# Twenty chunks of the modulation product in the recurrence's program instead of fourteen there and six in the first MLP's loop

### Which function is being tuned?

```python
mod = (jax.nn.silu(c) @ ada_w[l] + ada_b[l])[:, None, :]
sh1, sc1, g1, sh2, sc2, g2 = jnp.split(mod, 6, axis=-1)
h = rms_norm(x, norm_g[l, 0]) * (1 + sc1) + sh1
m, ... = even_mixer(h, ...)  # or odd_mixer
x = x + g1 * rms_norm(m, norm_g[l, 1])
h = rms_norm(x, norm_g[l, 2]) * (1 + sc2) + sh2
x = x + g2 * rms_norm(mlp(h, mlp_w1[l], mlp_w2[l]), norm_g[l, 3])
```

### What was edited?

All twenty chunks that setup leaves (eight of layer 0, twelve of layer 1) are done in the recurrence. Burst b is now issued after dense chunk d = 2b + 1, so there is one per two dense chunks, 40 in all, in chunks 1 to 79. The copy comes after the eviction of chunk d with d % 4 = 3, the turn and the addition after chunk d with d % 4 = 0. SyncE's loads are placed by a formula: with tile n's weights go those bursts b whose predecessor runs in tile n - 2. All seven sets of coefficients are made at the end of the recurrence. The MLP loop of trunk0 loses its loads, bursts, copy, turn, addition, the clearing of a bank and its semaphores. Loops of SyncE and ScalarE that had a first or last group written out for it become one loop.

```diff
@@ trunk @@
-        with_mod = not final
-        CH0 = 5
-        if with_mod:
-            wa = sb("ada_w", [P, 2, 4 * P])
-            mod_rows = sb("mod_rows", [P, 4 * P])
...
-            load_group(0)
-            with sp.Fori(1, G - 1) as g:
-                load_group(g, with_mod)
-            load_group(G - 1)
+            with sp.Fori(0, G) as g:
+                load_group(g)
...
             with pe.Fori(1, G - 1) as g:
                 for c in range(NC3):
-                    hidden_phase(g, c, False, lambda s: modulation(g, c, s))
+                    hidden_phase(g, c)
                 for c in range(NC3):
-                    down_phase(g, c, lambda s: modulation(g, 3 + c, s))
+                    down_phase(g, c)
...
-            with act.Fori(1, G - 1) as g:
+            with act.Fori(1, G) as g:
                 for u in range(4):
                     high_weights_of_group(g, u)
                 rest_of_group(g)
-                if with_mod:
-                    act.wait_ge(s_am, g * 4 + 1)
-                    act.activation(mod_rows[:, :], PS[:, 6, :], ACT.Copy).then_inc(s_ar, 1)
-            for u in range(4):
-                high_weights_of_group(G - 1, u)
-            rest_of_group(G - 1)
@@ recurrence @@
-    CHUNKS = [(0, c) for c in range(4, 12)] + [(1, c) for c in range(6)]
+    CHUNKS = [(0, c) for c in range(4, 12)] + [(1, c) for c in range(12)]
...
-                if 0 <= n - 2 < BURSTS:
-                    modulation(n - 2)
+                for b in range(BURSTS):
+                    if max(0, (2 * b - 1) // 3) == n - 2:
+                        modulation(b)
...
-                    if n % 2 == 0 and c == 0 and 2 <= n <= BURSTS:
-                        mod_turn(n // 2 - 1)
+                    d = NC3 * n + c
+                    if d % 4 == 0 and 1 <= d // 4 <= NCH:
+                        mod_turn(d // 4 - 1)
...
-                    if c == 1 and n < BURSTS:
-                        mod_burst(n)
-            mod_turn(NCH - 1)
+                    if d % 2 == 1 and d // 2 < BURSTS:
+                        mod_burst(d // 2)
...
-                    if c == NC3 - 1 and n % 2 == 1 and n < BURSTS:
-                        mod_copy(n // 2)
+                    d = NC3 * n + c
+                    if d % 4 == 3 and d // 4 < NCH:
+                        mod_copy(d // 4)
...
-                for l, g, m_at, plus in ((0, 1, 2, 0.0), (0, 2, 4, 1.0), (0, 3, 5, 0.0), (1, 0, 1, 1.0)):
+                for l, g, m_at, plus in ((0, 1, 2, 0.0), (0, 2, 4, 1.0), (0, 3, 5, 0.0), (1, 0, 1, 1.0), (1, 1, 2, 0.0),
+                                         (1, 2, 4, 1.0), (1, 3, 5, 0.0)):
...
-                    if n % 2 == 0 and c == 0 and 2 <= n <= BURSTS:
-                        mod_add(n // 2 - 1)
+                    d = NC3 * n + c
+                    if d % 4 == 0 and 1 <= d // 4 <= NCH:
+                        mod_add(d // 4 - 1)
...
-            mod_add(NCH - 1)
             coefs()
@@ odd_mixer @@
-            coefs()
```

More of the change, by code:

```diff
@@ L686, in trunk @@
             ready = lambda i: min(NC3, -(-(i + 1) * P // CW))
-        with_mod = not final
-        CH0 = 5
-        if with_mod:
-            wa = sb("ada_w", [P, 2, 4 * P])
-            mod_rows = sb("mod_rows", [P, 4 * P])
-            s_wa, s_am, s_ar, s_at, s_as, s_az = (sem(n) for n in (
-                "ada_w_in", "mod_mm", "mod_rows_out", "mod_turned", "mod_added", "mod_bank_zeroed"))
-            ada_v = core.ada_w[l + 1].rearrange("(k p) f -> p k f", p=P)
         freed_g = [9, 10, 11, 12, 30, 32, 34, 36]
@@ L706, in load_tile, with load_group @@
                              w.rearrange("(k p) f -> p k f", p=P)[:, :, at:at + P]).then_inc(s_raw[u % 2], 16)
[L708 to L713, removed]
+            def load_group(g):
                 for u in range(8):
[L715 to L718, removed]
                     sp.wait_ge(s_lo, g * 8 + (8 + u - 1))
@@ L891, in down_phase @@
                         step(f)
[L893 to L906, removed]
-                q.then_inc(s_at, 1)
-            def modulation(g, phase, s):
-                if not with_mod:
-                    return
-                if phase in (1, 2, 3, 4) and s == 7:
-                    mod_burst(g, phase - 1)
-                if phase == 5 and s == 4:
-                    mod_turn(g)
-            if with_mod:
-                pe.sem_inc(s_am, 1)
             for c in range(NC3):
@@ L1286, in _ @@
                     down(0, c, f, True)
-            if with_mod:
-                dve.memset(PS[:, 6, :], 0.0).then_inc(s_az, 1)
-                dve.sem_inc(s_as, 1)
             with dve.Fori(1, G - 1) as g:
@@ L2493, in odd_mixer @@
             "conv_mm", "conv_out", "window_sum", "window_mean", "pooled", "pool_mm", "pool_out"))
-        s_mu, s_muc, s_c, s_sq, s_sa, s_ss, s_rt, s_r, s_bc, s_y, s_o, s_mod = (sem(n) for n in (
+        s_mu, s_muc, s_c, s_sq, s_sa, s_ss, s_rt, s_r, s_bc, s_y, s_o = (sem(n) for n in (
             "mean_mm", "mean_out", "centred", "sq_out", "squares_added", "sumsq", "root_out", "rstd_out", "rstd_spread",
-            "normed", "conv_half_out", "coef_step"))
+            "normed", "conv_half_out"))
         PS = core.PS
@@ L2662, in glu @@
                 dve.tensor_copy(gx[:, :, CHI:], samples(A_[:, k, :])).then_inc(s_G, 1)
-            def coefs():
-                n = 0
-                for g, m_at, plus in ((1, 2, 0.0), (2, 4, 1.0), (3, 5, 0.0)):
-                    ng = core.vec[:, (4 + g) * KT:(4 + g + 1) * KT].unsqueeze(2).to_broadcast([P, KT, SEG])
-                    to = core.coef[:, 1, g].rearrange("p (k c) -> p k c", c=SEGP)[:, :, 0:SEG]
-                    mod = core.mod[:, 1, :].rearrange("p (f c) -> p f c", c=SEGP)[:, m_at * KT:(m_at + 1) * KT, 0:SEG]
-                    dve.tensor_scalar(to, mod, plus, None, ALU.add).then_inc(s_mod, 1)
-                    n += 1
-                    dve.wait_ge(s_mod, n)
-                    dve.tensor_tensor(to, to, ng, ALU.mult)
             dve.memset(G[:, :, 0:CHI], 0.0)
```

14 lines of the change are left out of this document (removed).

### What does the profiler show before the change?

The page is one execution under the profiler, slowest core; times in us unless marked ns, Lnnn a source line. Parts: engine busy times, 40 slices in busy tenths (PEclk is TensorE's granted clock), DMA queues, the critical chain, the costliest instruction groups (busy, mean ns, idle before and its releaser), DMA issues. The chain is left out here.

```text
span 3363.4 us, 44363 instructions
## 1 busy us (share of the span) xinstructions
PE 3034.1 (90%) x18088; PEld 2696.1 (80%) x18088; DVE 1192.5 (35%) x1924; ACT 973.4 (29%) x1418; POOL 550.2 (16%) x328
## 2 busy tenths in 40 slices
PE   5799999888876797999999999798697999999997
PEld 3788999733343697999999998793597999999997
DVE  4155651266522154222222226304335222222225
ACT  2233342266632232211112213211433112212221
POOL 1211011011112211211212212110121122212220
PEclk7899999899988898999999999898798999999998
DMA  5322223200065421112212114106221111111112
GB/s 224 113 83 89 78 82 100 81 11 1 5 209 163 125 77 50 51 57 69 75 50 68 57 44 135 47 15 154 91 62 59 35 50 50 44 31 50 50 46 99
DMA packets 240220, 250.38 MB, mean 74 GB/s; under 512 B 9203, under 2 KB 196007, under 8 KB 239813
## 3 DMA queue, kind: packets, MB, share of 16 engines
q1 hardware_dynamic: 224949, 216.90, 21.2%
q0 software_dynamic: 5120, 16.78, 1.6%
q10 hardware_dynamic: 10016, 14.80, 1.2%
HBM read 207.82 MB, written 29.99 MB: 71 GB/s over the span
## 5 line engine op out<-in xcount | busy, mean ns | idle before, releaser
L616 PE MATMUL PS<-trunk_x_hi,trunk_w_hi 128*128 128x364 f32 x2208 | 740.6, 335 | 95.0 <-POOL trunk_w_lo L763 37.6
L617 PE MATMUL PS<-trunk_x_lo,trunk_w_hi 128*128 128x364 f32 x2208 | 737.0, 334 | 0.0
L618 PE MATMUL PS<-trunk_x_hi,trunk_w_lo 128*128 128x364 f32 x2208 | 735.3, 333 | 0.0
L771 POOL TENSOR_TENSOR trunk_w_lo<-trunk_w_raw,trunk_w_hi 128x1024 fp32r<-128x1024 f32 x128 | 306.9, 2398 | 1354.2 <-ACT trunk_w_hi L979 1263.8
L616 PE MATMUL PS<-hidden,trunk_w_hi 128*128 128x364 f32 x1536 | 509.7, 332 | 0.0
L616 PEld LDWEIGHTS PS<-trunk_x_hi,trunk_w_hi 128*128 128x128 f32 x2208 | 423.9, 192 | 102.7 <-POOL trunk_w_lo L763 38.6
L617 PE MATMUL PS<-hidden,trunk_w_hi 128*128 128x364 f32 x1536 | 505.1, 329 | 0.0
L618 PE MATMUL PS<-hidden,trunk_w_lo 128*128 128x364 f32 x1536 | 504.8, 329 | 0.0
L617 PEld LDWEIGHTS PS<-trunk_x_lo,trunk_w_hi 128*128 128x128 f32 x2208 | 424.3, 192 | 0.0
L618 PEld LDWEIGHTS PS<-trunk_x_hi,trunk_w_lo 128*128 128x128 f32 x2208 | 423.5, 192 | 0.0
L1236 DVE TENSOR_TENSOR M<-M,PS 128x364 f32<-128x364 f32 x336 | 178.3, 532 | 465.2 <-PE PS L618 465.1
(11 more groups left out here) (368 smaller groups left out, 3479.7 us busy)
## 6 DMA issues: line engine op xcount, KB each, us to landing
trunk_w_raw<-mlp_w SPq DMA_DIRECT2D x128, 512.0 KB, 3.8
rec_ada_w<-ada_w SPq DMA_DIRECT2D x28, 1024.0 KB, 5.1
spare<-cache_sb_k SPq DMA_DIRECT2D x64, 256.0 KB, 3.2
values<-cache_sb_v POOLq DMA_DIRECT2D x64, 256.0 KB, 4.1
rec_w_raw<-even_w_in SPq DMA_DIRECT2D x28, 512.0 KB, 3.8
x_scratch<-x_new ACTq DMA_DIRECT2D x9, 1456.0 KB, 5.9
trunk_ada_w<-ada_w SPq DMA_DIRECT2D x24, 512.0 KB, 3.9
x_new<-x_scratch SPq DMA_DIRECT2D x6, 1456.0 KB, 11.2
```

The source lines that it names most:

```text
L616: pe.matmul(out, hi, xh, start=first, stop=False)
L617: pe.matmul(out, hi, xl, start=False, stop=False)
L618: return pe.matmul(out, lo, xh, start=False, stop=last)
L771: pool.tensor_tensor(wl[:, u % 4, :], raw[:, u % 2, :], wh[:, u % 4, :].bitcast(F32), ALU.subtract).then_inc(s_lo, 1)
```

### What were the times without the change?

| | |
|---|---|
| median of three runs | 3366.98 us |
| lowest, highest | 3362.43, 3375.03 us |
| profiled execution, its own time | 3365.0 us |
| its span, first to last instruction | 3363.4 us |
| mean granted TensorE clock | 0.945 |
| TensorE matmuls busy | 3034.1 us, 90% |
| VectorE, ScalarE, GpSimd busy | 35%, 29%, 16% |
| recurrence, first dense matmul to the next block's first | 103.8 to 641.7 us |
| trunk0's down phases 0 to 7, first addition to first addition | 1321.83 to 2028.93 us |
| the same in trunk1 | 2605.36 to 3277.68 us |

### What was predicted before the run?

TensorE's matmuls, busy 90% of the span, were taken as the bound. Trunk0 -34.8, recurrence +20.0 and its end -3.5 sum to -18.3 us, so about 3348 us, 0.55% below 3366.98; range 3338 to 3362, 8 in 10.

### Faster or slower?

About level: a run takes 0.45% less time than it did.

The changed kernel takes 3355.01 us (median of 12 runs, 3348.89 to 3359.35); the kernel before, run beside it, takes 3371.05 us. One of its twelve runs took 5565.95 us and is not among the fast runs that the ratio compares; without it the median of the kernel before is 3369.46 us. The ratio is 0.9955, interval 0.9946 to 0.9964, which is about 15 us less (12 to 18), 0.45%. In a later comparison the same kernel gave 0.9947 (0.9934 to 0.9961). So it is a little faster, by just under the 0.5% that the prediction took as its bound; the interval reaches over that bound. The profiled execution took 3355.37 us, its span is 3353.7, and the mean granted clock is 0.941; before it was 3365.0, 3363.4 and 0.945.

The account below looks back on a forecast made before the run.

Parts of the forecast that it names:

- Trunk0, -34.8 us: Trunk0's seven MLP periods, 707.10 us, come to run as trunk1's 672.32 once the modulation is gone.
- A burst 1.14 us with two matmuls or four, a turn 0.90: TensorE in the recurrence: 12 more bursts and 7 more turns between chunks add 20.0 us.
- Rival 1: A burst is paid by the matmul: each new burst of four costs 2.28 us, sum -4.6, 3362 us; chance 0.04.
- The end, -3.5 us: Behind the recurrence's last chunk: copy, turn, addition and coefficients no longer stand in a row, so the block ends sooner.
- Who queues behind what: ScalarE's copies and SyncE's loads and stores shift in their queues, within the room there; nothing on TensorE's path.
- rival 3: Weights come late through SyncE's queue at 13 tiles with two bursts: up to 40 us slower, 3387 us; chance 0.04.
- The clock, taken as zero: Recurrence's seven stretches at 1.2 GHz, 1.7 us each, taken as unchanged; bounds -12 to +12, 7 us either way.
- more than seven stretches at 0.50 in the recurrence: Between the first and last dense chunk, a listed sign that the forecast is wrong.
- Rival 2: More of the lower clock: the burst behind the outputs draws the thin stretch out, +7 us, 3355 us; chance 0.10.
- So I count no cover: TensorE's waits at step 2 of the recurrence hide none of the added bursts and turns, +20.0 us.
- The sum: Whole kernel: -34.8 for trunk0, +20.0 for the recurrence, -3.5 for its end, together -18.3 us.
- Faster by over 0.5%: Whole kernel's time below 3350.1 us; chance 0.57, against 0.39 within 0.5% and 0.04 slower.

Follow-up runs that it names:

- experiment 1: Kernel before with only trunk0's modulation left out (chunks 6 to 11 of layer 1 not computed): 3334.23 us, ratio 0.9892.
- experiment 2: Changed kernel with two of the four matmuls of each of the 40 bursts left out: 3357.14 us, ratio 0.9955.
- experiment 9: Changed kernel with the last chunk's copy, turn and addition behind the last dense chunk again: 3360.65 us, ratio 0.9969.
- experiment 6: Changed kernel with the matmuls of the four step 11 bursts, behind the heads' outputs, left out: 3346.64 us.
- experiment 4: Changed kernel; heads two to four: step 0's turn behind the gate sums, step 1's burst before step 2's turn of the values: 3347.97 us; repeated, 3349.86.
- experiment 7: Changed kernel with experiment 4's moves, step 11's bursts ahead of the outputs, and the first head's step 3 burst before the turn of the keys: 3348.35 us.

### Why was the prediction right, and where it missed?

- **Trunk0, -34.8 us: right.** 672.33 us for the seven periods after, and in experiment 1.
- **A burst 1.14 us with two matmuls or four, a turn 0.90: right where the clock is full.** Tiles of 15.11 and 14.07 us, 3.16 us for the first twelve chunks, and experiment 2. Rival 1, by which halving the matmuls had to give 23 us back, is excluded.
- **The end, -3.5 us: right.** 5.49 to 2.03 us, and putting it back costs 4 to 5 us with its fourteen operations (experiment 9).
- **Who queues behind what: right, with one figure off.** In step 7 ScalarE's copy started at 312.16, as the burst ended, and the exponential at 312.65, 0.6 us behind the burst's end, 0.4 before. In step 11 ScalarE took up the outputs 2.39 us behind TensorE's last one; before it was 1.87 ahead of that end, so 4.3 us later instead of 3.5, as the burst ran at the lower clock. Its square ended at 350.88, and the gate sums started at 353.96: no stall. The store of the sample states was issued at 366.33 and landed 7.6 us later, at 373.9; VectorE rewrote that tile at 378.25. Room was 4.3 us, not 2. No wait of ScalarE for weights stands in the recurrence, so rival 3 is gone. In trunk0 ScalarE waits four times for weights, 12.1 us together, and TensorE not once.
- **The clock, taken as zero: this is the step that failed.** The text called more than seven stretches at 0.50 in the recurrence a sign against the forecast, and there are twelve. Rival 2, with a chance of 0.10, had the number right, "each head pays two stretches there instead of one": so at four heads of four in the first two profiles of the changed kernel and at three in the third. It had two things wrong. Its reason, that the burst draws the thin stretch out, is not borne out: at equal places in the outputs the clock does the same with a burst behind them and without (the table at experiment 6). Why the outputs of the changed kernel come to meet the clock a good 1 us earlier than those of the kernel before stays open. And its price was mis-sized: 7 us over four heads was forecast, and the recurrence shows +2.8 beyond the burst and turn prices. Five more stretches at 1.7 us would be 8.5, and the three waits before the turn of the values gave up 4.6 of that (8.8 to 4.2 us), which leaves 3.9 beside the 2.8 measured.
- **"So I count no cover": wrong in part.** The waits of step 2 do not cover the new bursts where they stand, but they cover a low stretch that falls ahead of the turn of the values, and two pieces moved by one step go into them: 6.9 us (experiment 4).
- **The sum.** -18.3 forecast, about -15 measured. The recurrence's excess accounts for 2.8 us of that. The attention blocks are less plain. They took 684.2, 685.6 and 684.5 us in the three profiles of the changed kernel and 681.2 to 687.7 in the eight others whose recurrence is changed, and 680.1 to 680.3 in the three without the added bursts, with the same instructions. The low stretches in that window are 139.9 us in the first profile after and 131.6 in the one before, and half of the difference, 4.1 us, is just the growth. The other traces do not bear this out: experiment 4 has 129.7 us of them, fewer than before, and took 684.0, and experiment 7 has as many as after and took 681.2.

```profile
655.58:1339.61 684.03, 547.66 (x2606) 343.85 (x2607) 303.73 (x456) 302.92 (x434) 118.47 (x144) 0.91 0.26 82
656.28:1337.49 681.21, 549.03 (x2606) 345.74 (x2607) 304.16 (x456) 302.83 (x434) 118.49 (x144) 0.90 0.26 82
```

  So it may be the clock, by where its stretches fall and not by how many there are, but that is not shown; experiment 9 excludes the idle end alone, and the cause stays open. With these 4 us in full the sum would be -34.8 + 22.8 - 3.5 + 4.1 = -11.4, above the -12 to -18 of the comparison; the two profiled executions of the kernel before, 3365.0 and 3362.5 us, both lie below its medians of 3369.5 to 3372.5, so single profiles can't close this account.
- **The time.** 3348 us was forecast and 3355 measured, within 3338 to 3362. Of the 7 us some 2.5 are the base, 3369.46 us for the kernel before over the comparison and not 3367, and the rest the sum. "Faster by over 0.5%", given 0.57, did not come: the gain of 0.45% lies just inside the bound. The bound of "faster" was set so close to the forecast that 3 us decided it. That the time still fell in the range is owed in part to the waits of step 2, which hid more than half of the added low clock; the prediction had counted on none.

### What carries over to other kernels?

Price a moved piece by subtracting two loops that differ in nothing else, and ask whether it is paid by the instruction or by the group: here most of the forecast gain, 13.9 of 18.3 us, is that 24 half-filled bursts became 12 full ones, and 3.5 are the idle end. Then look where each copy lands in the other engine's stream. The same burst costs nothing in an existing wait and 1.14 us in a dense stretch at the full clock; so put it between the instruction that starts a long chain on other engines and the one that waits for its end. An experiment that moves a piece also moves everything behind it against the clock's low stretches. Before its effect is put down to the piece, compare places that lie alike in time, with the piece and without it; here that took the cause away from the burst. Where a forecast lies at the edge of what can be measured, give the clock a range and not zero.

### What did the runs show of the hardware?

TensorE counts as busy 3.40 of 3.40 us from 244.60 to 248.00, and the clock falls to 0.50 at the end of it. So the busy share alone doesn't tell why. The fall comes in the heads' outputs (first 128x128 products, then 128x8 and 64x512) or right behind them, 5.9 to 8.2 us from their start, in 49 of 56 heads. Where it comes within 7.0 us of that start the low clock lasts 6.8 us, and where it comes later 3.4, whether or not a burst of 9 columns stands behind the outputs (27 and 22 heads).

A burst of 9 columns takes 1.04 us of records at the full clock and 1.90 at the lower one.

The time of one kernel goes with its mean granted clock. In 44 runs beside the experiments the kernel before took from 3359.8 us at 0.947 to 3380.5 at 0.940, about 2 us for each 0.001 by the medians at either end (3365.5 and 3379.8); at 0.947 itself four runs lie 8 us apart. At the same granted clock, 0.943, the two kernels' medians are 3374.3 us (ten runs) and 3353.8 (four).
